# Seven result buffers in rotation, a third of the rotation sums on VectorE, and eight buffers for the first norm

### Which function is being tuned?

```python
h = _modulate(_rmsnorm(x, norm1_g), shift1, scale1)
q, k, v, p, gl = split(h @ w_in)              # 1024 | 1024 | 1024 | 512 | 2048
q, k = rmsnorm over 64 dims of each half head # latent tokens: then axial rotary
o = differential attention(q, k, v)           # latent queries also read 512 cached keys
merged = g0 * (rmsnorm(o) @ w_br_attn) + g1 * (pool(p) @ w_br_pool)
x = x + gate1 * (merged @ w_out)
h2 = _modulate(_rmsnorm(x, norm2_g), shift2, scale2)
gates = top 2 of 4 experts in the top 1 of 4 groups
x = x + gate2 * sum_e gates[e] * (silu(h2 @ w_gate[e]) * (h2 @ w_up[e])) @ w_down[e]
```

### What does the change do?

Three edits. The four tiles of an expert take buffers (4i + j) mod 7 instead of three that rotate over six and a seventh of its own for the fourth tile. In pass 1 the sum of the two rotary terms runs on VectorE for every third tile. The first norm is split in statistics with scaling (`norm_st`) and transposes (`norm_tr`); the scaled rows of all eight tiles have a buffer each, six of them in the tile of the keys (`KR`), and in pass 0 the second block's statistics and scaling stand ahead of the modulation's matmuls.

```diff
--- before.py
+++ after.py
@@ -555,20 +555,21 @@
         S.act(rstd[:, t0:t0 + n], ss[:, t0:t0 + n], AF.Ln, bias=EPS, scale=1.0 / 1024.0)
         S.act(rstd[:, t0:t0 + n], rstd[:, t0:t0 + n], AF.Exp, scale=-0.5)
 
-    def norm_pre(blk):
+    xq = [xn[0][:], xn[1][:]] + [KR[:, i * 1024:(i + 1) * 1024] for i in range(6)]
+
+    def norm_st(blk):
+        for t in range(4 * blk, 4 * blk + 4):
+            S.act(KR[:, 8320:9344], x1[:, t, :], AF.Square, accum_out=ss[:, t:t + 1])
+        rms_stat(4 * blk, 4)
+        for t in range(4 * blk, 4 * blk + 4):
+            S.ts('dve', xq[t], x1[:, t, :], rstd[:, t:t + 1], None, ALU.mult, None)
+
+    def norm_tr(blk):
         banks = [4 * blk + i for i in range(4)]
         for t in range(4):
-            tile = blk * 4 + t
-            if t == 0:
-                for t2 in range(4):
-                    S.act(KR[:, 8320 + (t2 % 2) * 1024:8320 + (t2 % 2 + 1) * 1024], x1[:, tile + t2, :], AF.Square,
-                          accum_out=ss[:, tile + t2:tile + t2 + 1])
-                rms_stat(tile, 4)
-            sl = tile % 2
-            S.ts('dve', xn[sl][:], x1[:, tile, :], rstd[:, tile:tile + 1], None, ALU.mult, None)
             for c in range(8):
                 bv = PSb[banks[c // 2]].rearrange("p (c t) -> p c t", c=2)
-                S.tr(bv[:, c % 2, t * 128:(t + 1) * 128], xn[sl][:, c * 128:(c + 1) * 128], ident[:])
+                S.tr(bv[:, c % 2, t * 128:(t + 1) * 128], xq[4 * blk + t][:, c * 128:(c + 1) * 128], ident[:])
 
     def norm_ev(blk, aT, shT):
         for c in range(8):
@@ -579,7 +580,9 @@
             else:
                 S.ts('dve', dst, bv[:, c % 2, :], aT[:, c:c + 1], shT[:, c:c + 1], ALU.mult, ALU.add)
 
-    norm_pre(0)
+    norm_st(0)
+    norm_tr(0)
+    norm_st(1)
     for u in range(4):
         ada_cols(u)
     for j in range(2):
@@ -796,8 +799,10 @@
             xload(1)
             S.dma('sp', g1b[:], g1row[0:1, :].to_broadcast([128, 1024]), 'g1b', kin=[('g1row', 0), ('g1row', 512)])
         for blk in range(2):
+            if p == 1:
+                norm_st(blk)
             if p == 1 or blk == 1:
-                norm_pre(blk)
+                norm_tr(blk)
             norm_ev(blk, a1T2[:, :, p], modT2[:, 0:8, p])
         if p == 0:
             late_consts()
@@ -924,7 +929,7 @@
                 for sidx in range(2):
                     sn = sg4[:, :, :, sidx, :].to_broadcast([128, 8, 2, 16])
                     S.tt('dve', qq[:, :, :, sidx, :], zz[:, :, :, 1 - sidx, :], sn, ALU.mult)
-                S.tt('pool', t1, t1, t2, ALU.add)
+                S.tt('dve' if n % 3 == 2 else 'pool', t1, t1, t2, ALU.add)
                 S.tt('pool', g8(qkb[b2]), g8(t1), rsb, ALU.mult)
 
         def qk_E3(n):
@@ -1287,7 +1292,7 @@
             s.main = True
             s.w = EW[i % NB]
             s.hs = [(4 * i + j) % 7 for j in range(4)]
-            s.ys = [(3 * i + j) % 6 for j in range(3)] + [6]
+            s.ys = [(4 * i + j) % 7 for j in range(4)]
             s.hsT = hsTs[i % 2]
             s.sc = [(4 * i + j) % 8 for j in range(4)]
             s.dm = [dmy[:, 4 * e + j:4 * e + j + 1] for j in range(4)]
```

### What did one profiled run look like?

How to read it: one execution, slowest core, us unless ns; L and a number is a source line. 1 busy time by engine, 2 the same in 40 slices (tenths; PEclk the granted TensorE clock), 3 DMA queues, 4 the chain that set the end, 5 groups by cost and what they waited for, 6 DMA issues and landing times.

```text
span 1399.1 us, 24851 instructions; the slowest of 8 cores (1378.6 to 1399.1 us)
## 1 busy us (share of the span) xinstructions
PE 1052.8 (75%) x7800; PEld 588.9 (42%) x7800; DVE 634.1 (45%) x1414; ACT 617.4 (44%) x988; POOL 532.3 (38%) x449
## 2 busy tenths in 40 slices
PE   1299787799971477699888999997128867868884
PEld 1244334444431233345555664443125445445552
DVE  1255446622285466641323323227615545645654
ACT  2257557532142443447888992214123323323330
POOL 2056223553495497702122215339423113313223
PEclk8599887699995699899999999999569989988998
DMA  9998969977999999999999756799969988989534
GB/s 223 150 143 138 202 127 139 129 144 97 118 179 166 174 201 129 129 112 127 111 110 113 109 85 172 99 117 183 232 204 283 260 221 222 262 208 237 122 81 78
DMA packets 122139, 221.60 MB, mean 158 GB/s; under 512 B 12588, under 2 KB 72012, under 8 KB 121432
## 3 DMA queue, kind: packets, MB, share of 16 engines
q0 software_dynamic: 92480, 127.02, 67.7%
q1 hardware_dynamic: 18408, 48.21, 11.6%
q10 hardware_dynamic: 11056, 44.04, 10.1%
HBM read 273.03 MB, written 89.06 MB: 259 GB/s over the span
## 4 chain that ended last, share of the span: by engine, by line
PE 53%; issue 12%; DMA 10%; POOL 9%; DVE 9%; ACT 4%; ACTq 1%; POOLq 1%; DVEq 0%; SPq 0%
PE psall L130 30%; PE psall L1355 8%; PE psall L128 7%; PE psall L1381 4%; POOL ACC L153 4%; PE psall L133 4%; DMA ring<-w_ada 3%; DMA y<-screp,effi 3%; DMA X<-x 3%; POOL PL L153 2%; ACT PL L150 2%; DVE PL L153 1%; POOL X L153 1%; DVE PL L163 1%; DMA y<-X 1%
## 5 line engine op out<-in xcount | busy, mean ns | idle before, releaser
L150 ACT ACTIVATE PL<-psall 128x1024 bf16<-128x1024 f32 x224 | 211.5, 1069 | 20.9 <-PE psall L130 20.2
L130 PE MATMUL psall<-ring,hT 128*128 128x512 bf16 x768 | 181.8, 387 | 0.0
L128 PE MATMUL psall<-X,PL 128*128 128x129 bf16 x1792 | 152.4, 230 | 17.6 <-DVE ACC L163 9.7
L130 PE MATMUL psall<-hT,ring 128*128 128x512 bf16 x640 | 149.8, 389 | 0.8 <-ACT ACC L173 0.8
L1392 POOL DMA_INDIRECT y<-PL,effi x32 | 47.5, 1485 | 255.3 <-DVE PL L1387 127.0
L128 PEld LDWEIGHTS psall<-X,PL 128*128 128x128 bf16 x1792 | 109.5, 102 | 72.4 <-issue 69.9
L153 DVE TENSOR_TENSOR PL<-psall,PL 128x512 f32<-128x512 f32 x64 | 44.0, 691 | 142.4 <-PE psall L130 135.6
L130 PEld LDWEIGHTS psall<-ring,hT 128*128 128x128 bf16 x768 | 74.2, 100 | 81.0 <-issue 6.6
L130 PE MATMUL psall<-ACC,KR 64*128 64x256 bf16 x896 | 93.7, 287 | 12.5 <-issue 6.3
L150 ACT ACTIVATE PL<-psall,cpkb 128x512 bf16<-128x512 f32 x64 | 43.6, 687 | 132.3 <-PE psall L130 132.3
L130 PEld LDWEIGHTS psall<-hT,ring 128*128 128x128 bf16 x640 | 63.8, 100 | 79.1 <-issue 8.1
(11 more groups left out here) (198 smaller groups left out, 1974.4 us busy)
## 6 DMA issues: line engine op xcount, KB each, us to landing
X<-x SPq DMA_DIRECT2D x32, 512.0 KB, 17.3
ring<-w_in POOLq DMA_DIRECT2D x14, 1024.0 KB, 37.1
ewb<-ew_gate POOLq DMA_DIRECT2D x14, 1024.0 KB, 33.6
ewb<-ew_up POOLq DMA_DIRECT2D x14, 1024.0 KB, 30.2
ewb<-ew_down POOLq DMA_DIRECT2D x28, 512.0 KB, 28.0
ring<-w_ada POOLq DMA_DIRECT2D x12, 1024.0 KB, 36.7
ACC<-ewb ACTq DMA_DIRECT2D x5, 2048.0 KB, 26.7
X<-ewb ACTq DMA_DIRECT2D x3, 3072.0 KB
```

What stands on the lines that cost most here:

```text
L128: return self.add('pe', lambda e: e.matmul(out, lhsT, rhs, start=start, stop=stop, skip_group_check=True), [lhsT, rhs], [out])
L130: return self.add('pe', lambda e: e.matmul(out, lhsT, rhs, start=start, stop=stop), [lhsT, rhs], [out])
L150: return self.add('act', lambda e: e.activation(out, in_, func, **kw), ins, outs)
```

### How long did it take before?

| | us |
|---|---|
| median of 3 runs (1394.69 to 1410.8) | 1396.34 |
| profiled execution, its own time | 1400.76 |
| span of its slowest core, core 4 | 1399.1 |
| spans of all cores | 1378.6 to 1399.1 |
| busy in that span: TensorE / VectorE / ScalarE / GpSimd | 1052.8 / 634.1 / 617.4 / 532.3 |
| share of the chain that ended last, core 4: scatters from the fourth tile's buffer | 2.8% |
| the same on core 0 (span 1396.3) | 6.4% |

### What was expected?

It took VectorE's in-order scatter waits to cost the experts, GpSimd to be busiest in the second pass's query stage, and x loading to bound that pass; 21 + 6 + 4 + 1 = 32 us off 1396 gave 1364 us, range 1347 to 1382.

### What happened to the run time?

Change in run time: +0.67%.

| | before | after |
|---|---|---|
| median of 20 runs each, us | 1399.03 | 1407.74 |
| ratio, 95% interval | | 1.0067, 1.0043 to 1.0092 |
| profiled execution, its own time, us | 1400.76 | 1403.66 |
| span of its slowest core, us | 1399.1 | 1402.1 |

What follows compares the result with a forecast made beforehand.

Steps and rivals of the forecast that it cites:

- the result buffers: Expert stage: seven rotating buffers remove 16 of 20 us of VectorE's scatter waits; with slow matmuls, 21 us together.
- the start: Start of the kernel: the second block's squares and transposes, done early, give about 4 us.
- the sums: Second pass's query and key stage: ten sums moved take 12.8 us off GpSimd; half counted, 6 us.
- The step that failed: Second pass, taken as bound by the loading of x: the eight row buffers give perhaps 1 us.
- The strongest rival: Experts' wait moves to another buffer and VectorE holds the query stage: 1382 us; chance of ending within 2%, 0.42.
- The slow matmuls: Expert stage: twelve down-projection matmuls behind a wait took 5.28 us instead of 2.60; about 5 us to be gained.

### Why was the prediction wrong?

It forecast 1364 us, 32 us less; the kernel became slower, by a ratio of 1.0067. The gains from the result buffers and from the start came in; the gain from the sums shows in the total, but for the most part not where it was expected. A loss that the prediction had not seen ate them all.

- **The main cause of the slowdown.** Six of the eight row buffers of the first norm lie in the tile of the keys, and at the start of the second pass the first pass's router scatters, the DMAs that carry the normed rows to the experts' slots, are still reading that tile. VectorE must wait with the third of eight tiles until the scatters of those rows have landed: one wait of 37.18 us, in which TensorE, ScalarE and GpSimd also stand still. From the issue of the last scatter to the second pass's first query reduction it takes 58.5 us, before the change 24.4 (means of the cores), a loss of 34.1 us. With the six buffers in a tile that no DMA reads at that time, and all else of the change kept, this stretch took 22.3 us and the kernel ran at 0.9832 of the one before (0.9749 to 0.9916). With the norm's edit alone the stretch took 57.4 us, and the ratio was 1.0146 (1.0091 to 1.0201).
- **The step that failed** is the last term of the sum, a gain of 1 us from the eight row buffers at the start of the second pass: "in the second pass, bound by the loading of x, the eight buffers give perhaps 1 us". It was a loss of 34.1 us. The second pass was taken as if only the loading of x could hold it. That the new buffers are old memory with readers of its own was not asked; the diff names the tile, and the router's code, which the diff does not show, reads the same tile by DMA. The scatters that read it stand in the trace before too, issued between 438.0 and 458.5 us, with nobody waiting. In that stretch the DMA engines were full, the weight copies under way from GpSimd's queue took 63 to 74 us to land and the loads of x 38 us: a scatter issued then could not be expected to land in the 11 us that a scatter into y takes in the expert stage. In the kernel with the sums alone moved, where nobody waits for them either, these scatters took 50.6 to 56.6 us.
- **The strongest rival** was put in the wrong place, at the result buffers of the experts: the wait for a scatter would only move to another buffer. It did not: with that edit alone VectorE's waits for scatters into y fell from 34 to 2 us on a core in the mean. The ratio was 0.9891 (0.9814 to 0.9967), some 15 us where 21 had been forecast, and the expert stage took 322.3 us where it had taken 341.4. Over all profiled kernels the stage took 322.3 to 323.9 us with the seven buffers and 335.9 to 341.4 us without, so 12 to 19 us less. The prediction read one scatter of the fourth tile in the chain; core 4's chain held three, 39 us together. The slow matmuls that it counted behind such waits are borne out: the down-projection matmuls took 121 us on a core in the mean with the seven buffers, and 124 to 126 us without.
- **The sums on VectorE** were put at 6 us, as half of the 12.8 us taken off GpSimd in the query and key stage of the second pass. Alone they gave 0.9951 (0.9923 to 0.9979), some 7 us. That the size fits is luck: the stage itself became only 1 to 2 us shorter. Of the 12.8 us, 9.9 came back as idle time of GpSimd before its remaining sums and products (9.8 us before, 19.7 after). The addition to VectorE was mis-sized too: 684 ns a sum was taken from a product that reads PSUM, and a sum took 930 ns, 9.3 us for ten. It cost nothing that shows, since VectorE still had idle time.
- **The start** was put at 4 us and gave 9.3. The statistics and the scaling of the second block no longer stand between the modulation and the first projections; its transposes begin at 54.20 us and not at 63.55, and the projections at 59.51 us and not at 67.30. The term was too small in part by a misreading: the squares of the block ran from 57.62 us, and the row at 60.64 us, taken for their beginning, is the last of them.

Without the failed term the forecast's sum is 31 us. The kernel with the row buffers moved to the other tile gave 1.68% of 1395.68 us, 23 us (interval 12 to 35). So the mechanisms of the result buffers and of the start were right. That the sum lies inside the interval says less, since one term was too large, one too small, and the sums' gain is not located.

A loss of clock in the wait is not borne out by the traces. TensorE's granted clock is 0.50, the lower of its two levels (1.2 of 2.4 GHz), from 430 to 480 us before the change as well, as TensorE has little work there in both.

### What carries over to other kernels?

A buffer that is free for the engines may still be the source of a DMA under way: before memory is reused, list all its readers, in code that the diff doesn't show too, and price the wait by how long DMAs issued in that very stretch take to land. An engine that works in order passes such a wait on to all who need its next results, here to TensorE, ScalarE and GpSimd's loads at once. When several edits are timed together, a stage table of both traces shows at once which one lost: here -17.5, -9.3 and +34.1 us in three stretches. Such a table is of one execution each; a difference of a few us in a long stretch, as the -5.7 here in one that the edits barely touch, has to be held against further kernels before it is explained.

### What did the runs show of the hardware?

The router's scatters of the first pass, sixteen from GpSimd, took 51 to 61 us to land; those of the second pass, of the same form and from the same tile, 2.7 to 8.6 us (changed kernel, core 4, fourteen of each). At the pass boundary they stood behind three weight copies that GpSimd had issued at 411 to 416 us and that landed at 472.8, 480.4 and 487.6 us, after 61 to 72 us; the scatters landed from 486.7 to 499.8 us. The Trainium skill, "DMA: Bandwidth & Descriptors", section "Two DMAs through the same engine are not ordered", says that within one queue of one DMA engine the descriptors start in order; these landings agree with it, and no run here took the copies away to show it alone.

Of VectorE's moved sums, two float operands of 128x512 from SBUF, the shortest took 692 ns, and the median on core 4 was 1007. GpSimd's products decide between the two. On the eight cores of the changed kernel, the 14 sums of 80 during which GpSimd computed nothing took 692 or 693 ns; the other 66 began while one of GpSimd's products was running and took 710 to 1071 ns, the longer the more of that product was left, while the products took 1035 to 1058 ns in all cases. The Trainium skill, "VectorE: DVE Perf Modes", section "The TRN2 errata — SBUF-src ops pay a fixed extra latency per instruction", gives 691 ns for a float add of this length; the sums that ran alone agree, those beside a product do not.
